# Layer norm shared between three engines, weight slots by filling order, and inputs loaded in order

## The chip, the cores and the metric

One Trainium2 chip, 8 cores. Every core runs the same program on its own share: two context sequences of 256 tokens and one latent sequence of 1024 tokens, 1536 columns. There is no traffic between cores. The time is device microseconds of the slowest core; 3 runs of the kernel before gave 2538.73 to 2541.34, median 2540.03.

## The reference, cut to what matters

```python
for l in range(DEPTH):                                   # 4 layers
    h = x * (1.0 + sc1) + sh1                            # sh, sc, g = split(silu(c) @ w_mod[l] + b_mod[l], 6)
    q, k, v, p = split(h @ w_in[l])                      # 8 query heads, 2 key heads, 512 pooling channels
    mix = concat([attend(q, k, v), pool(p)]) @ w_out[l]  # latent: window of 128 and all context keys, rotary
    x = layer_norm(ALPHA * x + g1 * mix, ln1_g, ln1_b)
    h = x * (1.0 + sc2) + sh2
    u = depthwise_conv3(h @ w_up[l])                     # 2 * 2816 channels
    ff = (silu(u_gate) * u_a) @ w_down[l]
    x = layer_norm(ALPHA * x + g2 * ff, ln2_g, ln2_b)

def layer_norm(x, g, b):                                 # over the 1024 features
    mu = mean(x); var = mean((x - mu) ** 2)
    return (x - mu) * rsqrt(var + eps) * g + b
```

## The kernel before, in words

Everything is kept feature-major: `xT` and `hT` hold 8 chunks of 128 features by 1536 tokens, in f32 and bf16. Tokens 0 to 511 are the context ("P"), 512 to 1535 the latent part ("S"). Five raw engine programs are written out by hand, in program order, with one semaphore for each kind of event; the order of an engine's instructions is the order in the code.

A layer goes through five stages. `stage_a` projects queries, keys and values (the line of `feature_major` is L442 of TensorE's rows) and applies the rotary tables on VectorE; the S part begins at step `K_S`. `stage_b` is attention and pooling. `proj_ln(l, 1)` multiplies with `w_out`, adds the residual and normalises. Then come the FFN's tiles, `up` (L642 for P, L442 for S): 22 pairs of 128 channels, each with a P tile of 16 matmuls and an S tile of 32; `TILES` gives their order, with P three tiles ahead in the first 14 and P just before S in the last 8. After tile 13 `down_a` multiplies the first 14 channel tiles with `w_dna` (24 blocks, P of 14 matmuls and S of 28). `proj_ln(l, 2)` does the other 8 tiles with `w_dnb` and the second norm.

Weights come through a ring of five slots of 1 MB (bf16), filled by GpSimd's DMAs, which cast from f32. `ring_order` lists the pieces: four modulation pieces, `q`, `kv`, `p`, `out` (2), `up` (11), `dna` (4), `dnb` (2), and 12 modulation pieces of the next layer between the tiles, the eighth of them (number 7) behind `down_a`. A planner, `fills`, gives every piece a slot when the program is written: that whose present piece is used up first, by the place in GpSimd's order at which TensorE has passed it (`passed`). GpSimd waits for the old piece's last use and issues the load; what comes later on GpSimd stands behind that wait. In the FFN GpSimd also multiplies the two halves of each tile (`gate`, L355), and applies the norm's gain and shift to `xT` (`affine`, L363).

A norm stage runs over 24 products p: three blocks of 512 tokens (tb 0 is P), 8 feature chunks each. TensorE makes product p (8 matmuls, L625) and, for product p - 3, two matmuls of all ones that add up values and squares over the features (L595, L597). VectorE adds the residual into `xT` (L1024). ScalarE rounds it to bf16 (`ybf`, L796) and squares it (`ysq`, L797). When a block's eight sums are there, ScalarE takes mean and squared mean (`moments`, L779, L780), VectorE the variance (L1008), ScalarE the reciprocal root (`rstd`, L786, L788). VectorE then subtracts the mean (L1035) and multiplies (L1037) chunk by chunk, twelve products behind, and ScalarE writes `hT` for the next stage (`out`, L811). `last_sums` are the sums of the last two products; TensorE does them after the first tile (or after two projections) of the next stage.

At the start SyncE loads the vectors, all of `x` and the rotary tables, while GpSimd loads weights; ScalarE makes all of the first `hT` (L702) before it copies the first queries (L708).

Of the kernel before, what the change touches and what calls it, by code (L numbers as in the profile page):

```python
# [12 lines left out]
D = 1024  # L13
# [5 lines left out]
NS = 5  # L19
# [79 lines left out]
class Homes:  # L99
# [20 lines left out]
    def ended(self, key, name, event):  # L120
        self.ends[key] = (name, event)

    def end(self, key):
        return self.ends.get(key)


EVENTS = ('const', 'vecs', 'constb', 'mod', 'mods', 'coef', 'coefs', 'silu0', 'h0', 'proj', 'rope', 'q32', 'roped', 'rtmp', 'qcopy', 'kvst', 'vcopy',
          'border', 'pp', 'p32', 'psum', 'dT', 'pmap', 'poolT', 'kvout', 'kld', 'vld', 'sinkx', 'kzero', 'vones',
          'score', 'expd', 'masked', 'pv', 'den', 'normd', 'turn', 'turned', 'prod', 'resid', 'ybf', 'ysq', 'sums', 'stat', 'stata', 'cent', 'norm', 'hA', 'xaff', 'yaff',
# [3 lines left out]
def build_once(known):  # L133
# [24 lines left out]
    with ExitStack() as st:  # L158
# [60 lines left out]

        cur[0] = 6144  # L220
# [69 lines left out]
        def _(e):  # L290
            e.dma_start(out=identb[:], in_=ident_d).then_inc(S['constb'].sem, S['constb'].did('ident', 16))
            def fills():
                full = {}
                for key in ring_order():
                    i = len(full) if len(full) < NS else min(range(NS), key=lambda j: places.get(full[j], (0, 0, 0)))
                    full[i] = key
                    before = rings.take(key, [i])
                    yield [places.get(p, (0, 0, -1)) for p in before]
                    for p in before:
                        end = rings.end(p)  # L300
                        if end is not None:
                            e.wait_ge(S[end[0]].sem, S[end[0]].at(end[1]))
# [26 lines left out]
            def borders(l):  # L329
                if l > 0:  # L330
                    e.wait_ge(S['norm'].sem, S['norm'].at((l - 1, 2, 2, 7)))
# [32 lines left out]

            for l in range(DEPTH):
# [37 lines left out]
        def _(e):  # L403
            ctr = [0]

            def claim(t, bb):
                for p in banks.take(t, bb):
                    end = banks.end(p)
                    if end is not None:
                        e.wait_ge(S[end[0]].sem, S[end[0]].at(end[1]))  # L410
# [804 lines left out]
```

## Time and profile before

| what | value |
|---|---|
| median of 3 runs | 2540.03 us |
| the profiled execution | 2538.63 us; span 2537.1 us on the slowest core, and 1.5 us around it |
| spans of the 8 cores | 2524.3 to 2537.1 us |
| granted TensorE clock, mean of a core | 0.942 to 0.945 |
| busy: TensorE, VectorE, ScalarE, GpSimd | 84%, 59%, 47%, 24% |
| chain that ended last | TensorE 62%, VectorE 17%, unexplained issue 7%, ScalarE 6%, DMA 6% |

Busy times are of the slowest core. Matmuls are pipelined and their ends modelled, so a matmul's mean duration is longer than the pitch between two. "Waited for" names what ended an idle stretch, by semaphore events. A granted clock of 1.00 is 2.4 GHz.

### The profile page before, as it was taken

The page shows a single profiled execution, that of the slowest core. Times are in us where ns is not written, and L with a number is a line of the kernel's source. Part 1 is how long each engine was busy: PE and PEld are TensorE (multiplying, and loading weights), DVE is VectorE, ACT ScalarE, POOL GpSimd, SP SyncE. Part 2 cuts the span into 40 slices and gives each one's busy share as a digit, 9 for nine tenths or more (in the row PEclk, how much of TensorE's full clock was granted, in tenths as well). Part 3 has the DMA queues.
Part 4 walks back from the last instruction along what each step waited for, and adds up shares of the span by engine and source line. Part 5 has one row for each costly group of instructions (what it writes and reads, how often), then busy time and mean ns, then how long its engine had stood idle before and what let it go on. Part 6 is the DMA issues. An engine that isn't in the chain of part 4 may idle for free.

```text
span 2537.1 us, 35991 instructions; the slowest of 8 cores (2524.3 to 2537.1 us)
## 1 busy us (share of the span) xinstructions
PE 2137.7 (84%) x12223; PEld 1013.3 (40%) x12432; DVE 1502.1 (59%) x2031; ACT 1190.8 (47%) x1585; POOL 616.9 (24%) x581
## 2 busy tenths in 40 slices
PE   2588899969967989988977798996997788999895
PEld 1244344434434434434433443443443443444342
DVE  0255877237657587515665768741756568872566
ACT  1365754024737565303473675410455567550347
POOL 1021154013023035302203304520310420540220
PEclk9799899989989999999999999998998998999898
DMA  9382156166220015507421112543622101220502
GB/s 185 97 137 47 34 82 96 31 102 108 53 42 18 18 24 98 104 17 133 76 46 34 18 34 36 98 75 64 119 42 46 34 18 34 38 49 5 100 1 100
DMA packets 34128, 158.30 MB, mean 62 GB/s; under 512 B 5664, under 2 KB 11040, under 8 KB 19104
## 3 DMA queue, kind: packets, MB, share of 16 engines
q0 software_dynamic: 23120, 139.50, 31.9%
q1 hardware_dynamic: 10832, 16.49, 2.0%
q8 instruction: 106, 1.74, 0.3%
q14 instruction: 70, 0.57, 0.1%
HBM read 287.08 MB, written 8.39 MB: 116 GB/s over the span
## 4 chain that ended last, share of the span: by engine, by line
PE 62%; DVE 17%; issue 7%; ACT 6%; DMA 6%; SPq 1%; DVEq 0%; POOL 0%; another core or an unknown queue 0%; ACTq 0%; POOLq 0%
PE ps L442 35%; PE ps L642 10%; PE ps L625 7%; DVE xT L1035 4%; DVE xT L1037 3%; PE ps L571 3%; DVE xT L1024 2%; DMA xT<-x_in 2%; DMA ring<-w_up 2%; PE ps L523 2%; ACT U L749 1%; SPq L387 1%; PE ps L433 1%; DMA ring<-w_dna 1%; PE ps L463 1%
## 5 line engine op out<-in xcount | busy, mean ns | idle before, releaser
L442 PE MATMUL ps<-hT,ring 128*128 128x512 bf16 x3128 | 716.2, 386 | 97.4 <-ACT U L708 53.9
L849 ACT ACTIVATE U<-ps,vecs 128x512 f32<-128x512 f32 (+1 forms) x352 | 338.4, 988 | 798.2 <-PE ps L642 504.7
L442 PEld LDWEIGHTS ps<-hT,ring 128*128 128x128 bf16 x3168 | 314.6, 100 | 489.1 <-issue 132.6
L1064 DVE SCALAR_TENSOR_TENSOR U<-ps,vecs,U 128x510 f32<-128x510 f32 (+1 forms) x352 | 356.4, 1012 | 241.1 <-ACT U L849 241.0
L355 POOL TENSOR_TENSOR U<-U 128x512 bf16<-128x512 f32 (+1 forms) x176 | 319.4, 1815 | 661.6 <-ACT U L854 661.6
L625 PE MATMUL ps<-U,ring 128*128 128x512 bf16 x1513 | 375.3, 392 | 19.9 <-DVE U L1066 16.9
L1066 DVE SCALAR_TENSOR_TENSOR U<-ps,vecs,U 128x510 f32<-128x510 f32 (+1 forms) x352 | 357.5, 1016 | 37.0 <-DVE U L1064 0.5
L642 PE MATMUL ps<-hT,ring 128*128 128x512 bf16 x1349 | 316.5, 386 | 48.1 <-DMA ring<-w_up 44.3
L442 PE MATMUL ps<-U,ring 128*128 128x512 bf16 x1317 | 289.8, 379 | 3.6 <-DMA ring<-w_dna 2.2
L625 PEld LDWEIGHTS ps<-U,ring 128*128 128x128 bf16 x1536 | 153.1, 100 | 209.0 <-issue 43.3
L642 PEld LDWEIGHTS ps<-hT,ring 128*128 128x128 bf16 x1408 | 137.3, 99 | 209.3 <-issue 55.7
L1024 DVE SCALAR_TENSOR_TENSOR xT<-ps,coef,xT 128x512 f32<-128x512 f32 x192 | 142.9, 748 | 125.6 <-PE ps L625 117.9
L442 PEld LDWEIGHTS ps<-U,ring 128*128 128x128 bf16 x1344 | 131.1, 98 | 160.8 <-issue 3.6
L1080 DVE SCALAR_TENSOR_TENSOR xT<-ps,coef,xT 128x512 f32<-128x512 f32 (+1 forms) x64 | 65.1, 1017 | 217.9 <-PE ps L442 212.6
L749 ACT ACTIVATE U<-ps 128x1024 bf16<-128x1024 f32 x184 | 181.3, 1024 | 24.0 <-PE ps L523 23.1
L796 ACT CAST U<-xT 128x512 bf16<-128x512 f32 x192 | 117.6, 612 | 129.8 <-DVE xT L1024 116.8
L811 ACT ACTIVATE hT<-xT,coef 128x512 bf16<-128x512 f32 x168 | 135.9, 812 | 70.1 <-DVE xT L1037 68.5
L854 ACT ACTIVATE U<-U 128x512 f32<-128x512 f32 (+1 forms) x176 | 147.1, 836 | 28.0 <-DVE U L1066 28.0
L1035 DVE TENSOR_TENSOR xT<-xT,U 128x512 f32<-128x512 f32 x192 | 131.4, 684 | 39.1 <-ACT U L788 39.1
L1037 DVE TENSOR_TENSOR xT<-xT,U 128x512 f32<-128x512 f32 x192 | 133.0, 692 | 20.1
L304 POOL DMA_DIRECT2D ring<-w_mod x48 | 26.7, 560 | 456.6 <-PE ps L442 198.1
L363 POOL TENSOR_SCALAR xT<-xT,vecs 128x512 f32<-128x512 f32 x168 | 133.0, 797 | 0.9
(89 smaller groups left out, 1743.9 us busy)
## 6 DMA issues: line engine op xcount, KB each, us to landing
ring<-w_mod POOLq DMA_DIRECT2D x48, 1024.0 KB, 11.2
ring<-w_up POOLq DMA_DIRECT2D x44, 1024.0 KB, 10.0
ring<-w_dna POOLq DMA_DIRECT2D x16, 896.0 KB, 9.7
ring<-w_out POOLq DMA_DIRECT2D x8, 1024.0 KB, 8.6
ring<-w_dnb POOLq DMA_DIRECT2D x8, 1024.0 KB, 12.8
y<-xT SPq DMA_DIRECT2D x24, 256.0 KB, 2.0
ring<-w_q POOLq DMA_DIRECT2D x4, 1024.0 KB, 9.6
xT<-x_in SPq DMA_DIRECT2D x8, 512.0 KB, 57.3
```

Source lines behind the costliest of these rows:

```text
L355: e.tensor_tensor(out=mT[:, j % HALF, c0:c0 + n], in0=a_buf[:, 0:n], in1=g_buf[:, 0:n], op=ALU.mult).then_inc(S['gated'].sem, S['gated'].d ...
L442: ins = e.matmul(ps[:, 2 * s + h, :], lhs(k), rhs(k, c0 + h * 512, c0 + (h + 1) * 512), start=k == 0, stop=k == k_n - 1)
L625: ins = e.matmul(ps[:, bk, :], w[:, k, (dc % 4) * 128:(dc % 4 + 1) * 128], rhs, start=k == 0, stop=k == 7)
L642: ins = e.matmul(ps[:, bk, :], w[:, k, o + jj * 128:o + jj * 128 + 128], hT[:, k, 0:512], start=k == 0, stop=k == 7)
L749: e.activation(PT[n % 4], flat(s), AF.Exp, scale=SCALE).then_inc(S['expd'].sem, S['expd'].did((l, n)))
L849: e.activation(buf[:, 0:w], src, AF.Identity, bias=vecs[:, cbc + ch:cbc + ch + 1], scale=vecs[:, cwc + ch:cwc + ch + 1]).then_inc(S['ida'] ...
L854: e.activation(g_buf[:, 0:w], g_buf[:, 0:w], AF.Silu).then_inc(S['silu'].sem, S['silu'].did((l, j, sg)))
L1024: e.scalar_tensor_tensor(out=xv, in0=ps[:, bank(('prod',) + k)[0], :], scalar=cf(l % 2, K_G1P if which == 1 else K_G2P, cond, dc), in1=xv, ...
L1035: e.tensor_tensor(out=xv, in0=xv, in1=lnm[tb % 2], op=ALU.subtract).then_inc(S['cent'].sem, S['cent'].did(k))
L1037: e.tensor_tensor(out=xv, in0=xv, in1=lnq[tb % 2], op=ALU.mult).then_inc(S['norm'].sem, S['norm'].did(k))
L1064: e.scalar_tensor_tensor(out=tv[:, :, 1:L], in0=sv[:, :, 0:L - 1], scalar=vecs[:, c_0:c_0 + 1], in1=tv[:, :, 1:L], op0=ALU.mult, op1=ALU.a ...
L1066: e.scalar_tensor_tensor(out=tv[:, :, 0:L - 1], in0=sv[:, :, 1:L], scalar=vecs[:, c_2:c_2 + 1], in1=tv[:, :, 0:L - 1], op0=ALU.mult, op1=A ...
```

## The change

It has seven parts.

- Ring: the planner breaks ties between slots by which was filled first, not by the lowest number.
- Order of tiles: behind `down_a`, P tiles run one ahead of S (`14P 15P 14S 16P 15S ...`).
- Start: `x` goes from SyncE's queue to GpSimd's, context chunks ahead of `q`, latent ones ahead of `p`, with a wait for latent chunk 5 before `p`; SyncE waits for the fourth modulation piece before the rotary tables. The odd latent chunks of the first `hT` are made by VectorE, and ScalarE's even ones stand behind its copies of the P projections.
- Norm, rounding: `ybf` is written by GpSimd (`round_in`), ScalarE only squares.
- Norm, steps: centring and scaling take two chunks at a time, at the places of `NORM_AT`, one step per product; variance stands ahead of the residual; `rstd` follows `moments` at once. The ones are 1/1024, so sums are means.
- Norm, last block: pairs 1 and 3 are centred by GpSimd, pairs 0 and 2 by VectorE, which then scales all four.
- Norm, last sums: after half of the first up tile (or after the first projection).

```diff
-TILES += [(j, sg) for j in range(HALF, 22) for sg in 'PS']
+TILES += [(HALF, 'P')]
+for j in range(HALF, 22):
+    TILES += ([(j + 1, 'P')] if j < 21 else []) + [(j, 'S')]
...
+NORM_AT = {(p, tb): x for tb in range(2) for p, x in zip(range(8 * tb + 10, 8 * tb + 18), ((kind, j) for j in range(4) for kind in ('cent', 'mul')))}
+POOL_CENT = (1, 3)
...
             def fills():
-                full = {}
-                for key in ring_order():
-                    i = len(full) if len(full) < NS else min(range(NS), key=lambda j: places.get(full[j], (0, 0, 0)))
-                    full[i] = key
+                full, filled = {}, {}
+                for n, key in enumerate(ring_order()):
+                    i = n if n < NS else min(range(NS), key=lambda j: (places.get(full[j], (0, 0, 0)), filled[j]))
+                    full[i], filled[i] = key, n
...
+                    if key == ('q', 0):
+                        load_x('P')
+                    elif key == ('p', 0):
+                        load_x('S')
+                        e.dma_start(out=identb[:], in_=ident_d).then_inc(S['constb'].sem, S['constb'].did('ident', 16))
+                        e.wait_ge(x_ld['S'][5].sem, x_ld['S'][5].at(0))
...
+            def round_in(l, which, p):
+                tb, dc = p // 8, p % 8
+                e.wait_ge(S['resid'].sem, S['resid'].at((l, which, tb, dc)))
+                if p >= 3:
+                    e.wait_ge(S['sums'].sem, S['sums'].at((l, which, p - 3)))
+                e.tensor_copy(ybf[p % 3], xT[:, dc, tb * 512:(tb + 1) * 512]).then_inc(S['ybf'].sem, S['ybf'].did((l, which, p)))
+
+            def proj_ln(l, which):
+                for p in range(NP):
+                    round_in(l, which, p)
+                e.wait_ge(S['stata'].sem, S['stata'].at((l, which, 2, 'mean')))
+                e.wait_ge(S['ysq'].sem, S['ysq'].at((l, which, NP - 1)))
+                for j in POOL_CENT:
+                    xv = xT[:, 2 * j:2 * j + 2, 1024:1536]
+                    e.tensor_tensor(out=xv, in0=xv, in1=lnm[0].unsqueeze(1).to_broadcast([128, 2, 512]), op=ALU.subtract).then_inc(S['centp'].sem, S['centp'].did((l, which, j)))
...
                 masks(l)
+                proj_ln(l, 1)
                 fills_until((l, 1, -1))
...
                         affine(l, 1, i)
+                proj_ln(l, 2)
...
-            for sg in 'PS':
-                c0, n = SEG[sg][:2]
-                for c in range(8):
-                    e.dma_start(out=xT[:, c, c0:c0 + n], in_=x_in[c, :, c0:c0 + n]).then_inc(x_ld[sg][c].sem, x_ld[sg][c].did(0, 16))
+            e.wait_ge(r_ld[3].sem, r_ld[3].at(('mod', 0, 3)))
...
-                        if step == 1 and l > 0:
+                        if step == 0 and l > 0:
                             last_sums(l - 1, 2)
...
+                        if j == 0 and o == 0:
+                            last_sums(l, 1)
...
+                    if l == 0 and n == K_S:
+                        e.activation(sinkx[:], vecs[:, V_SINK:V_SINK + 32], AF.Exp).then_inc(S['sinkx'].sem, S['sinkx'].did(0))
+                        first_h('S', range(0, 8, 2))
...
-                e.activation(lnm[tb % 2], ps[:, s0, :], AF.Identity, scale=1.0 / D).then_inc(S['stata'].sem, S['stata'].did(k + ('mean',)))
-                e.activation(lnq[tb % 2], ps[:, s0, :], AF.Square, scale=1.0 / D).then_inc(S['stata'].sem, S['stata'].did(k + ('square',)))
+                e.activation(lnq[tb % 2], ps[:, s0, :], AF.Square).then_inc(S['stata'].sem, S['stata'].did(k + ('square',)))
+                e.copy(lnm[tb % 2], ps[:, s0, :]).then_inc(S['stata'].sem, S['stata'].did(k + ('mean',)))
...
-            e.memset(ones[:], 1.0)
+            e.memset(ones[:], 1.0 / D)
...
+                if l == 0:
+                    e.wait_ge(S['coef'].sem, S['coef'].at(('start', 0)))
+                    for c in range(1, 8, 2):
+                        e.wait_ge(x_ld['S'][c].sem, x_ld['S'][c].at(0))
+                        e.tensor_scalar(out=hT[:, c, 512:1536], in0=xT[:, c, 512:1536], scalar1=cf(0, K_A1, 1, c), scalar2=cf(0, K_B1, 1, c), op0=ALU.mult, op1=ALU.add).then_inc(S['h0v'].sem, S['h0v'].did(('S', c)))
...
+                e.tensor_tensor(out=xv, in0=xv, in1=over_pair(lnm[tb % 2]), op=ALU.subtract).then_inc(S['cent'].sem, S['cent'].did(k))
...
+                if tb == 2 and j in POOL_CENT:
+                    e.wait_ge(S['centp'].sem, S['centp'].at((l, which, j)))
+                else:
+                    e.wait_ge(S['cent'].sem, S['cent'].at(k))
+                e.tensor_tensor(out=xv, in0=xv, in1=over_pair(lnq[tb % 2]), op=ALU.mult).then_inc(S['norm'].sem, S['norm'].did(k))
...
             def proj_ln(l, which):
-                for p in range(NP + LAG_N):
+                for p in range(NP + 2):
+                    if p in (10, 18):
+                        variance(l, which, (p - 10) // 8)
                     if p < NP:
                         residual(l, which, p)
...
-                    if p in (10, 18):
-                        variance(l, which, (p - 10) // 8)
-                    if p >= LAG_N:
-                        normalised(l, which, p - LAG_N)
-                    if p == NP + 1:
-                        variance(l, which, 2)
+                    normal_steps(l, which, p)
+                variance(l, which, 2)
+                for j in range(4):
+                    if j not in POOL_CENT:
+                        centre(l, which, 2, j)
+                for j in range(4):
+                    scale(l, which, 2, j)
```

The rest of the diff carries a bank's end as a list of events and renames what follows from the parts above.

## Rows read from the trace of the kernel before

**Rows 1.** Waits of TensorE, whole span: us in total, times, longest.

```profile
PE ps L433 <- DMA ring<-w_mod: 63.5, 7, 16.7
PE ps L442 <- ACT U L708: 53.9, 4, 22.3
PE ps L642 <- DMA ring<-w_up: 44.3, 4, 11.5
PE ps L442 <- DVE U L1066: 40.9, 4, 10.5
PE ps L595 <- ACT U L796: 21.1, 18, 2.0
```

**Rows 2.** Waits of TensorE in the first 135 us.

```profile
PE ps L433 <- DMA ring<-w_mod: 35.7, 4, 16.7
```

**Rows 3.** Timeline after `down_a`, layer 0: start, us, engine, [idle before <- releaser].

```profile
513.88 0.53 POOL L304 DMA_DIRECT2D ring<-w_mod  x1 [66.41 <-PE ps L442]
524.61 0.53 POOL L304 DMA_DIRECT2D ring<-w_up  x1 [10.20 <-PE ps L433]
...
523.07 0.99 PE L433 MATMUL ps<-scT,ring 128*128 128x2 bf16 x32 [9.74 <-DMA ring<-w_mod]
535.12 5.74 PE L642 MATMUL ps<-hT,ring 128*128 128x512 bf16 x15 [11.05 <-DMA ring<-w_up]
```

**Rows 4.** Timeline of TensorE, the first latent projection.

```profile
87.71 4.90 PE L442 MATMUL ps<-hT,ring 128*128 128x512 bf16 x11 [22.28 <-ACT U L708]
```

**Rows 5.** Timeline of TensorE after `down_a`, layer 3.

```profile
2363.95 4.00 PE L642 MATMUL ps<-hT,ring 128*128 128x512 bf16 x9 [10.70 <-DMA ring<-w_up]
```

**Rows 6.** Timeline of TensorE, products 21 to 23 of the first norm, layer 0.

```profile
269.33 0.38 PE L595 MATMUL ps<-U,ones 128*128 128x512 bf16 x1 [1.81 <-ACT U L796]
...
270.08 3.51 PE L625 MATMUL ps<-U,ring 128*128 128x512 bf16 x8
...
273.93 1.89 PE L625 MATMUL ps<-U,ring 128*128 128x512 bf16 x8
```

**Rows 7.** DMA queues, first 130 us: packets, MB, share of 16 engines.

```profile
q0 software_dynamic: 2347, 9.69, 45.6%
q1 hardware_dynamic: 4112, 8.62, 21.9%
```

**Rows 8.** Windows, that first product: engines' busy us, then PEclk, DMA share, GB/s.

```profile
270.00:273.40 3.40, 3.40 (x10) 1.23 (x10) 2.48 (x5) 3.23 (x6) 0.00 (x0) 0.53 0.63 130
```

**Rows 9.** Groups by line and shape, whole span: busy us, mean ns.

```profile
L1024 DVE SCALAR_TENSOR_TENSOR xT<-ps,coef,xT 128x512 f32<-128x512 f32 x192 | 142.9, 748 | 125.6 <-PE ps L625 117.9 <-remote 7.7
L945 DVE SCALAR_TENSOR_TENSOR U<-U 128x1024 bf16<-128x1024 f32 x16 | 19.6, 1226 | 1.7
L363 POOL TENSOR_SCALAR xT<-xT,vecs 128x512 f32<-128x512 f32 x168 | 133.0, 797 | 0.9
L355 POOL TENSOR_TENSOR U<-U 128x512 bf16<-128x512 f32 x88 | 111.8, 1270 | 400.7 <-ACT U L854 400.7
L355 POOL TENSOR_TENSOR U<-U 128x1024 bf16<-128x1024 f32 x88 | 207.6, 2359 | 260.8 <-ACT U L854 260.8
L811 ACT ACTIVATE hT<-xT,coef 128x512 bf16<-128x512 f32 x168 | 135.9, 812 | 70.1 <-DVE xT L1037 68.5
```

**Rows 10.** Timeline of VectorE and GpSimd in attention, layer 1.

```profile
783.58 1.22 DVE L934 TENSOR_TENSOR U<-U 128x1037 f32<-128x1037 f32 x1
783.63 2.11 POOL L344 TENSOR_SCALAR_AFFINE_SELECT U<-U 128x1024 bf16<-128x1024 bf16 x1 [1.68 <-ACT U L749]
...
827.34 1.09 POOL L344 TENSOR_SCALAR_AFFINE_SELECT U<-U 128x1024 bf16<-128x1024 bf16 x1 [4.83 <-ACT U L749]
827.62 1.36 DVE L934 TENSOR_TENSOR U<-U 128x514 f32<-128x514 f32 x1
```

**Rows 11.** Timeline at the end of the first norm, layer 0.

```profile
297.01 0.69 DVE L1037 TENSOR_TENSOR xT<-xT,U 128x512 f32<-128x512 f32 x1
300.88 1.44 PE L442 MATMUL ps<-hT,ring 128*128 128x512 bf16 x3 [9.95 <-DVE U L1066]
```

More of the change, by code:

```diff
@@ L218, in up_before, with h0_of @@
             return j - 2 if j > 1 else None
+        def h0_of(sg, c):
+            return 'h0v' if sg == 'S' and c % 2 == 1 else 'h0'
         cur[0] = 6144
@@ L299, in fills @@
                     for p in before:
-                        end = rings.end(p)
-                        if end is not None:
-                            e.wait_ge(S[end[0]].sem, S[end[0]].at(end[1]))
+                        for name, event in rings.end(p):
+                            e.wait_ge(S[name].sem, S[name].at(event))
+                    if key == ('q', 0):
[4 more added lines that the diff above has]
+                        e.wait_ge(x_ld['S'][5].sem, x_ld['S'][5].at(0))
                     src, w = ring_src(key)
@@ L330, in borders @@
                 if l > 0:
-                    e.wait_ge(S['norm'].sem, S['norm'].at((l - 1, 2, 2, 7)))
+                    e.wait_ge(S['norm'].sem, S['norm'].at((l - 1, 2, 2, 3)))
                 for sg in 'PS':
@@ L407, in claim @@
                 for p in banks.take(t, bb):
-                    end = banks.end(p)
-                    if end is not None:
-                        e.wait_ge(S[end[0]].sem, S[end[0]].at(end[1]))
+                    for name, event in banks.end(p):
+                        e.wait_ge(S[name].sem, S[name].at(event))
             def slot(t):
@@ L628, in proj_ln @@
                 for i in range(2):
-                    rings.ended((('out', 'dnb')[which - 1], l, i), 'prod', (l, which, 2, 3 + 4 * i))
+                    rings.ended((('out', 'dnb')[which - 1], l, i), ('prod', (l, which, 2, 3 + 4 * i)))
                     passed[(('out', 'dnb')[which - 1], l, i)] = (l, 1, -1) if which == 1 else (l + 1, 0, -2)
@@ L804, in out @@
                 xv = xT[:, c, c0:c0 + 512]
-                e.wait_ge(S['norm'].sem, S['norm'].at(k))
+                e.wait_ge(S['norm'].sem, S['norm'].at((l, which, tb, c // 2)))
                 if which == 2 and l == DEPTH - 1:
@@ L1007, in variance @@
                 e.wait_ge(S['stata'].sem, S['stata'].at(k + ('square',)))
-                e.scalar_tensor_tensor(out=lnq[tb % 2], in0=ps[:, s1, :], scalar=1.0 / D, in1=lnq[tb % 2], op0=ALU.mult, op1=ALU.subtract).then_inc(S['stat'].sem, S['stat'].did(k))
-                banks.ended(('sums', l, which, tb), 'stat', k)
+                e.tensor_tensor(out=lnq[tb % 2], in0=ps[:, s1, :], in1=lnq[tb % 2], op=ALU.subtract).then_inc(S['stat'].sem, S['stat'].did(k))
+                banks.ended(('sums', l, which, tb), ('stat', k), ('stata', k + ('mean',)))
             def residual(l, which, p):
@@ new lines, in pair_of, with over_pair, centre @@
+            def pair_of(tb, j):
+                return xT[:, 2 * j:2 * j + 2, tb * 512:(tb + 1) * 512]
+            def over_pair(v):
+                return v.unsqueeze(1).to_broadcast([128, 2, 512])
+            def centre(l, which, tb, j):
+                k, xv = (l, which, tb, j), pair_of(tb, j)
+                if j == 0:
+                    e.wait_ge(S['stata'].sem, S['stata'].at((l, which, tb, 'mean')))
+                    e.wait_ge(S['resid'].sem, S['resid'].at((l, which, tb, 7)))
+                    e.wait_ge(S['ybf'].sem, S['ybf'].at((l, which, 8 * tb + 7)))
+                    e.wait_ge(S['ysq'].sem, S['ysq'].at((l, which, 8 * tb + 7)))
+                e.tensor_tensor(out=xv, in0=xv, in1=over_pair(lnm[tb % 2]), op=ALU.subtract).then_inc(S['cent'].sem, S['cent'].did(k))
@@ L1039, in proj_ln, with normal_steps @@
+            def normal_steps(l, which, p):
+                for tb in range(2):
+                    if (p, tb) in NORM_AT:
+                        kind, j = NORM_AT[(p, tb)]
+                        (centre if kind == 'cent' else scale)(l, which, tb, j)
             def proj_ln(l, which):
-                for p in range(NP + LAG_N):
+                for p in range(NP + 2):
+                    if p in (10, 18):
+                        variance(l, which, (p - 10) // 8)
                     if p < NP:
```

105 lines of the change are left out of this document (48 added, 57 removed).

## Prediction

> **What bounds the kernel now.** I read the waits of TensorE first, as it is the engine that the others feed. They [rows 1] fall into four places.
>
> Two are weight loads that come too late. TensorE waits 63.5 us for `w_mod`, of which 35.7 us are the first four pieces at the start [rows 2]; that leaves 27.8 us in three layers. It waits 44.3 us for `w_up`, once in each of the four layers. The timeline of layer 0 [rows 3] shows both right after `down_a`, 9.74 us and 11.05 us. GpSimd's rows say why: its load of that piece stood 66.41 us waiting for TensorE's `down_a` and went out at 513.88, and the next `up` load only at 524.61, after the piece had been used. Following the planner explains it. A slot becomes free at a place in the order, and `up` 6, the four `dna` loads and modulation piece 7 all end at one place. The tie goes to the lowest slot number, so piece 7 is put where `dna` 3 lies, the last of them to end, and `up` 7 where piece 7 lies: two loads one behind the other, in the open. Layer 3 has no piece, and `up` 7 follows `dna` 3 alone.
>
> The third place is the start: the first latent projection begins at 87.71, after 22.28 us of waiting [rows 4], last for a head copy that stands on ScalarE behind the latent `h` chunks, which wait for `x`.
>
> The fourth is the layer norm. In its middle TensorE stops for ScalarE's rounded copy (21.1 us in all), and at its end for the last block: 40.9 us before the FFN in four layers, and 53.9 - 22.3 = 31.6 us at the three changes of layer.
>
> **Ring slots.** With ties broken by filling order I went through the planner again. Piece 7 takes the slot of piece 6, which is free before `down_a`, `up` 7 that of `dna` 0, `up` 8 that of `dna` 1. `dna` 0 ends a third of the way into `down_a` (8 of 24 half blocks), and the load of `up` 7 took 10.5 us from issue to use [rows 3], so all are there some 30 us early. The waits of 27.8 + 44.3 = 72.1 us go. TensorE also restarts slowly: 15 matmuls in 5.74 us [rows 3] and nine in 4.00 [rows 5], where eight at full clock take 1.89 [rows 6], so 3.5 and 2.1 would do: some 2 us lost in each of four layers. Together 80 us. What is late next: piece 10 now waits for `up` 7 and its last tile's gate. By 0.216 us a matmul it is wanted 47 us after `down_a` and that tile's matmuls end at 25; with 10.5 to land it is in time if the gate lags by less than 11 us. I count nothing; each us more would show in three layers.
>
> **P tiles one ahead behind `down_a`.** The number of PSUM slots taken is unchanged, so the last S tile still ends in the bank of the second norm's first product, and that wait stays. Zero, hidden under the S tiles' matmuls.
>
> **Start.** In the first 130 us the software queue moved 9.69 MB in 45.6% of the engines' time and the hardware queue 8.62 MB in 21.9% [rows 7]: 6.1 and 3.3 us per MB, and 88 us in all, so the engines are full until the last `x` lands at about 83. Ahead of it went everything, also `p`, two modulation pieces and small loads, 3.4 MB written by casting loads. The change puts these behind `x` (`p` waits for latent chunk 5): 3.4 x 6.1 = 21 us. Head copies now stand before the latent chunks and VectorE takes half of those, worth 1 to 2 us more. I take 22. Moved past: `q` stands behind the context `x` on GpSimd's queue and lands at about 43, eight us before it is used now; SyncE's rope tables stand behind its wait for the fourth piece, GpSimd's pool weights and cached keys behind that for chunk 5; they are used 10 to 40 us later than they land, and past that cover would cost what they are late. No row shows f32 on the software queue. At the hardware queue's price the 22 stand; at the cast price 6.3 MB of `x` cost 2.8 us/MB more, 17 us, and 5 are left. I take the former, since a cast reads twice the bytes that it writes, and 6.1 is about twice 3.3. The Trainium skill (DMA: Bandwidth & Descriptors, "SWDGE vs HWDGE vs iDMA") sends plain transfers to the hardware queues; that speaks against this move, and the fixed 2 us a transfer of its "Anatomy of one DMA — SWDGE (gpsimd) path", were none overlapped, would take 32 us for 16 of them and make the start a loss of 10. The full engines of [rows 7] leave no room for such gaps on the casting loads.
>
> **Middle of the layer norm.** ScalarE loses the copies, GpSimd gains 192. The nearest one-input row is 0.80 us, the two-input one 1.27 [rows 9]; I take 0.8. VectorE's step over two chunks is 1.23 us by the nearest 128x1024 row. So VectorE needs 0.75 + 1.23 + 0.1 = 2.08 us per product, where TensorE takes 2.16 with its sums (8 + 2 matmuls at 0.216). Copy and step get in each other's way: an affine select of 1.09 us lasts 2.11 when it starts behind VectorE's addition, and an addition of 514 columns, 0.7 us free, lasts 1.36 behind the select [rows 10]. Each waits for the other's end. But the residual reads PSUM, so the copy fits beside the next residual, and as sums lag by three products, a step of delay is covered. TensorE's hiccup goes: the wait, and then a first product of 3.51 us instead of 1.89 [rows 6] while the granted clock is 0.53 [rows 8], near the lower level of 1.2 GHz. Eight times 1.62 is 13, with the 21.1 of waiting 34 us. Variance now stands ahead of a residual and puts VectorE 1.5 us late at product 18, so I keep 30. Bounds: 34, and a loss if the copy is dearer (rival 3).
>
> **End of the layer norm.** In layer 0 the last product ends at 275.8 [rows 6], VectorE's last scaling at 297.7, and TensorE resumes at 300.88, 25 us after the product [rows 11]. Now sums come one or two us earlier, after half an up tile. VectorE finishes block 1 (three pair steps, 3.7 us) and the variance; then come centrings, 2 x 1.23 there and 2 x 2.36 on GpSimd (the gate's 1024 row), and four scalings, 4.9. If both engines centre freely, scaling starts 7.9 us after the product and ends at 12.9; ScalarE's eight `hT` (0.81 each) with the tile's two reads end at 17, and TensorE resumes near 18: a gain of 7, and about 1 of clock. If they exclude each other, the centrings take 4.7 + 2.5 in a row, scaling ends at 17.6, `hT` at 22, and TensorE resumes at 22.8: a gain of 2.3, at a change of layer 1.9. I take exclusion, since [rows 10] are the nearest (VectorE with two SBUF inputs, GpSimd reading SBUF): 4 x 2.3 + 3 x 1.9 + 2.4 at the end of layer 3 = 17 us. Free it would be 4 x 8 + 3 x 8 + 7 = 63. The Trainium skill (SBUF — State Buffer, "Who interferes with whom") makes it a rule for any such pair: whichever starts first has the shared port for its whole instruction. By it the sum is the 17, and sharing the centring buys nothing that VectorE alone would not.
>
> GpSimd's queue: behind its copies now stand the FFN's loads of piece 0 and `up` 3. They go out now after products 19 and 23 and then after the last centring, some 18 and 10 us later, for use in tiles S1 and P6, over 30 us after the norm; that covers them, and without it up to 10 us per layer would show. The pool weights, cached keys and affines of the next layer stand there too, under stage A. The constants 1/D cost nothing.
>
> **Sum.** 80 + 22 + 30 + 17 = 149 us off the profiled execution's 2538.6 gives 2389.6. The runs' median lies 1.4 above that execution: 2391.
>
> **Rivals.**
> 1. The last block's centrings overlap after all: 46 us more, 2345. Against it [rows 10]; for it, that no row has GpSimd's two-input form beside such a VectorE step. 0.15.
> 2. `x` on the software queue costs the cast price: 17 us less, 2408. 0.20. (The skill's DMA page, above, would put it later still.)
> 3. GpSimd's copy is as dear as 1.27: with the step 2.5 us, above TensorE's 2.16, in 14 products of each norm. 8 x 14 x 0.34 = 38, and the 30 are lost: 2459. 0.10.
> 4. The ring change doesn't do what it says, because GpSimd, in order, stands at another wait until `down_a` is over: 2391 + 80 = 2471. 0.04.
> 5. Slower than before: the copy becomes the bound of the whole norm. Beyond 0.93 us each of the 112 copies beside a step costs TensorE its excess. With the 30 lost, 119 us more eat the gain, 1.06 a copy: it decides from 2.0 us on. At GpSimd's dearest row, 2.36, it is about 2391 + 30 + 112 x 1.43 + 80 x 0.2 = 2597. The one-input row is far below. 0.04.
>
> My forecast has 0.47. The range 2340 to 2440 takes in the first two rivals and leaves 0.18 out. About 0.2% is what a measurement of this kernel tells from no change: 0.96 faster, 0.01 within, 0.03 slower, splitting rival 5 about its point.
>
> **What would show it.** Right: no wait for `w_mod` or `w_up` after `down_a`; the first latent projection near 65; no wait for a rounded copy above 1 us; pair steps of 1.23 us, longer where a copy runs; in the last block GpSimd's and VectorE's centrings never at once, and TensorE still idle 5 us or so before the first S tile. Wrong: a wait for piece 10, copies over 1 us, products of the norm further apart than 2.2 us, or `x` landing after 70.

## The result and the profile after

The changed kernel takes 2379.65 us (median), against 2539.53 for the kernel before in the same runs: ratio 0.9363, 95% interval 0.9342 to 0.9383. The forecast was 2391 (2340 to 2440). A time is the median of all runs of a kernel; its ratio leaves out the runs in which the four cores of one die ran longer at a lower granted clock (without these the medians here are lower by at most 2.2 us), and where a kernel below has no ratio, too few other runs were left and their times are given singly.

The profiled execution took 2377.66 us, span 2376.1 on the slowest core. By marks in TensorE's timeline (starts and ends of the norms' products and of `down_a`, resumptions) the 161.0 us between the two spans divide so:

| stretch | before | after | difference | forecast |
|---|---|---|---|---|
| start to the first latent projection | 87.71 | 71.24 | -16.5 | -22 |
| products of the norm, eight stages | 454.4 | 420.1 | -34.4 | -30 |
| last product to resuming, seven norms, and to the end of the span in the eighth | 198.5 | 165.9 | -32.6 | -17 |
| end of `down_a` to tile `14P`, and from there to the second norm, four layers | 441.1 | 360.4 | -80.7 | -80 |
| all the rest | | | +3.2 | 0 |

TensorE's waits (us in total, times, longest) answer [rows 1, 2]; `feature_major` is now L472, products L655.

```profile
PE ps L463 <- DMA ring<-w_mod: 30.0, 4, 13.3
...
PE ps L472 <- DVE U L1123: 23.1, 4, 5.8
...
PE ps L472 <- ACT hT L843: 18.5, 3, 6.2
PE ps L655 <- DVE U L1123: 16.9, 4, 4.2
```

The `w_mod` waits are the four pieces of the start; none is left after `down_a`, and `w_up` has no row. What is left at the end of a norm is the pair L1123 and L843. The wait of the second norm's first product for its bank is still there (16.9).

The timeline around `down_a`, layer 0, answers [rows 3] (start, us, engine, then [idle before <- releaser]).

```profile
424.35 0.54 POOL L320 DMA_DIRECT2D ring<-w_mod  x1
441.90 0.53 POOL L320 DMA_DIRECT2D ring<-w_up  x1 [17.01 <-PE ps L472]
...
489.54 0.94 PE L463 MATMUL ps<-scT,ring 128*128 128x2 bf16 x32
490.34 7.07 PE L672 MATMUL ps<-hT,ring 128*128 128x512 bf16 x32
```

The loads of piece 7 and of `up` 7 go out 65 and 48 us ahead of their use, while `down_a` runs; the 32 matmuls of the next two tiles take 7.07 us at a granted clock of 1.00, so the slow restart is gone as well.

The start, ScalarE, VectorE and TensorE, answers [rows 4].

```profile
64.12 0.59 ACT L773 CAST U<-ps 128x512 bf16<-128x512 f32 x1
64.21 0.97 DVE L1002 TENSOR_SCALAR hT<-xT,coef 128x1024 bf16<-128x1024 f32 x1 [1.81 <-DMA xT<-x_in]
64.73 1.28 ACT L750 ACT_TABLE_LOAD   x1
66.02 0.23 ACT L750 ACTIVATE sinkx<-vecs 128x32 f32<-128x32 f32 x1
66.16 4.62 ACT L733 ACTIVATE hT<-xT,coef 128x1024 bf16<-128x1024 f32 x4
71.24 5.28 PE L472 MATMUL ps<-hT,ring 128*128 128x512 bf16 x12 [8.12 <-ACT hT L733]
```

The last `x` landed at 64.2, which answers rival 2: in the first 130 us the software queue moved 18.34 MB in 74.3% of the engines' time and the hardware queue 2.33 MB in 6.3%, 5.3 us per MB on the software queue where [rows 7] gave 6.1. That queue mixes casting and plain loads; the latent `x` alone, 4.19 MB, landed between 51.2 us, where `kv` had landed, and 64.1, which is 3.1 us per MB. But TensorE waits for ScalarE's four chunks, which stand behind its copies of the P projections (the last is L773) and a table load.

The groups of the new instructions (us busy, mean ns) answer [rows 9].

```profile
L386 POOL CAST U<-xT 128x512 bf16<-128x512 f32 x192 | 203.3, 1059 | 234.6 <-DVE xT L1059 233.8 <-PE ps L627 0.7
L395 POOL TENSOR_TENSOR xT<-xT,U 128x1024 f32<-128x1024 f32 x16 | 46.3, 2915 | 16.9 <-ACT U L814 16.9
```
```profile
L1075 DVE TENSOR_TENSOR xT<-xT,U 128x1024 f32<-128x1024 f32 x80 | 129.6, 1627 | 0.0
L1085 DVE TENSOR_TENSOR xT<-xT,U 128x1024 f32<-128x1024 f32 x96 | 115.2, 1219 | 3.0 <-ACT U L822 2.2
```

Scaling (L1085) has VectorE's free duration, 1.22 us. Centring, the same form, is dearer by 0.41 in the mean: of the ten in a norm seven keep 1.22, the one beside GpSimd's last copy takes 1.63, and the two of the last block 2.78 and 3.36. GpSimd's copy takes 0.61 us in a norm's first ten products, where no step runs, and 1.41 beside a step.

The end of the first norm, layer 0, answers [rows 11]; the last product's sums aside, the products end at 255.8.

```profile
260.51 5.79 POOL L395 TENSOR_TENSOR xT<-xT,U 128x1024 f32<-128x1024 f32 x2 [2.12 <-ACT U L814]
261.32 6.07 DVE L1075 TENSOR_TENSOR xT<-xT,U 128x1024 f32<-128x1024 f32 x2
267.31 4.62 DVE L1085 TENSOR_TENSOR xT<-xT,U 128x1024 f32<-128x1024 f32 x4
268.62 4.34 ACT L843 ACTIVATE hT<-xT,coef 128x512 bf16<-128x512 f32 x6 [4.27 <-DVE xT L1085]
276.98 3.57 PE L472 MATMUL ps<-hT,ring 128*128 128x512 bf16 x8 [5.76 <-DVE U L1123]
```

Two centrings of VectorE last 6.07 us while GpSimd's two last 5.79, 6.9 from the first start to the last end: about what 2 x 2.36 and 2 x 1.22 make in a row (7.2). Each of VectorE's ends 1.1 us behind one of GpSimd's, and GpSimd's second ends 2.2 us behind VectorE's first: the rows overlap, but the work is done in turns.

### The profile page after: what moved, and what is told of

It is laid out like the page before. It is cut to its first block, busy times and chain, and to the rows that moved or that the text cites. A ratio compares the mean times of both kernels' runs of the same rounds, so it can differ in the third digit from the quotient of the medians.

```text
span 2376.1 us, 36364 instructions; the slowest of 8 cores (2367.6 to 2376.1 us)
## 1 busy us (share of the span) xinstructions
PE 2141.1 (90%) x12432; PEld 1011.9 (43%) x12432; DVE 1493.3 (63%) x1827; ACT 1079.8 (45%) x1389; POOL 874.7 (37%) x805
## 4 chain that ended last, share of the span: by engine, by line
PE 76%; DVE 10%; issue 6%; ACT 4%; DMA 3%; POOL 1%; DVEq 0%; ACTq 0%; POOLq 0%
PE ps L472 38%; PE ps L655 15%; PE ps L672 11%; PE ps L601 3%; PE ps L625 2%; PE ps L627 2%; DMA ring<-w_q 2%; PE ps L553 1%; PE ps L463 1%; DVE U L965 1%; PE ps L493 1%; DMA ring<-w_dna 1%; DVE U L984 1%; PE ps L572 1%; DVE U L986 1%
## 5 line engine op out<-in xcount | busy, mean ns | idle before, releaser
L472 PE MATMUL ps<-hT,ring 128*128 128x512 bf16 x3168 | 720.5, 387 | 49.7 <-DVE U L1123 23.1
L880 ACT ACTIVATE U<-ps,vecs 128x1024 f32<-128x1024 f32 (+1 forms) x352 | 338.7, 989 | 721.2 <-PE ps L672 426.9
L371 POOL TENSOR_TENSOR U<-U 128x1024 bf16<-128x1024 f32 (+1 forms) x176 | 319.3, 1814 | 561.4 <-ACT U L885 561.4
L472 PEld LDWEIGHTS ps<-hT,ring 128*128 128x128 bf16 x3168 | 314.6, 100 | 446.0 <-issue 89.8
L1121 DVE SCALAR_TENSOR_TENSOR U<-ps,vecs,U 128x1023 f32<-128x1023 f32 (+1 forms) x352 | 356.3, 1012 | 195.6 <-ACT U L880 195.6
L655 PE MATMUL ps<-U,ring 128*128 128x512 bf16 x1536 | 374.9, 390 | 17.4 <-DVE U L1123 16.9
L1123 DVE SCALAR_TENSOR_TENSOR U<-ps,vecs,U 128x1023 f32<-128x1023 f32 (+1 forms) x352 | 357.4, 1015 | 37.4 <-DVE U L1121 0.9
L472 PE MATMUL ps<-U,ring 128*128 128x512 bf16 x1344 | 291.2, 379 | 2.3 <-DMA ring<-w_dna 2.3
L386 POOL CAST U<-xT 128x512 bf16<-128x512 f32 x192 | 203.3, 1059 | 234.6 <-DVE xT L1059 233.8
L655 PEld LDWEIGHTS ps<-U,ring 128*128 128x128 bf16 x1536 | 153.2, 100 | 210.1 <-issue 39.7
L829 ACT ACTIVATE U<-xT 128x512 bf16<-128x512 f32 x192 | 120.2, 628 | 211.1 <-DVE xT L1059 211.1
L472 PEld LDWEIGHTS ps<-U,ring 128*128 128x128 bf16 x1344 | 131.0, 98 | 160.9 <-issue 3.7
L885 ACT ACTIVATE U<-U 128x1024 f32<-128x1024 f32 (+1 forms) x176 | 147.3, 837 | 25.1 <-DVE U L1123 25.1
L843 ACT ACTIVATE hT<-xT,coef 128x512 bf16<-128x512 f32 x168 | 129.4, 802 | 29.9 <-DVE xT L1085 29.9
L360 POOL TENSOR_SCALAR_AFFINE_SELECT U<-U 128x1024 bf16<-128x1024 bf16 x56 | 78.4, 1400 | 175.0 <-ACT U L783 175.0
L1075 DVE TENSOR_TENSOR xT<-xT,U 128x1024 f32<-128x1024 f32 x80 | 129.6, 1627 | 0.0
```

What stands on the lines that cost most here:

```text
L371: e.tensor_tensor(out=mT[:, j % HALF, c0:c0 + n], in0=a_buf[:, 0:n], in1=g_buf[:, 0:n], op=ALU.mult).then_inc(S['gated'].sem, S['gated'].d ...
L386: e.tensor_copy(ybf[p % 3], xT[:, dc, tb * 512:(tb + 1) * 512]).then_inc(S['ybf'].sem, S['ybf'].did((l, which, p)))
L472: ins = e.matmul(ps[:, 2 * s + h, :], lhs(k), rhs(k, c0 + h * 512, c0 + (h + 1) * 512), start=k == 0, stop=k == k_n - 1)
L655: ins = e.matmul(ps[:, bk, :], w[:, k, (dc % 4) * 128:(dc % 4 + 1) * 128], rhs, start=k == 0, stop=k == 7)
L880: e.activation(buf[:, 0:w], src, AF.Identity, bias=vecs[:, cbc + ch:cbc + ch + 1], scale=vecs[:, cwc + ch:cwc + ch + 1]).then_inc(S['ida'] ...
L885: e.activation(g_buf[:, 0:w], g_buf[:, 0:w], AF.Silu).then_inc(S['silu'].sem, S['silu'].did((l, j, sg)))
```

## The experiments

Each is an edit of the changed kernel, but for the second, which is one of the kernel before.

**The old tie rule.**

```diff
-i = n if n < NS else min(range(NS), key=lambda j: (places.get(full[j], (0, 0, 0)), filled[j]))
+i = n if n < NS else min(range(NS), key=lambda j: places.get(full[j], (0, 0, 0)))
```

> The changed kernel with the old tie rule of the ring (lowest slot number), all else kept. If the tie rule alone removed the waits after down_a: about 2380 + 80 = 2460 us, with waits of 9 to 10 us for the eighth modulation piece and about 11 us for the next up load back in the trace. Rival, that the new order of tiles or GpSimd's new order did it: within 10 us of 2380 and no such waits.

Measured: 2445.86 us, ratio 0.9617 (0.9598 to 0.9636), 66 us above the changed kernel; 67.9 of the 80.7 us behind `down_a` are back. TensorE's waits:

```profile
PE ps L463 <- DMA ring<-w_mod: 57.7, 7, 13.3
PE ps L672 <- DMA ring<-w_up: 33.9, 3, 11.9
```

Both waits are back in three layers, but `w_up` not in layer 3. With the new order of tiles the old rule puts layer 3's `up` 7 where `dna` 1 lies instead of `dna` 3, by the planner followed: there either edit removes the stall, which is why the 80 us that were expected are not all back.

**The new tie rule alone, in the kernel before.**

```diff
-i = len(full) if len(full) < NS else min(range(NS), key=lambda j: places.get(full[j], (0, 0, 0)))
+i = n if n < NS else min(range(NS), key=lambda j: (places.get(full[j], (0, 0, 0)), filled[j]))
```

> The kernel before with the new tie rule alone. If the four places add up: 2540 - 80 = 2460 us, no wait after down_a, and the layer norm's hiccups (21 us of waiting for the rounded copy) and tails (about 10 us each) as before. Rival, that the gain needs the other parts (one tile ahead, the copies off ScalarE): 2500 us or more.

Measured: 2462.90 us, ratio 0.9688 (0.9669 to 0.9707), 78 us below the kernel before. From the end of `down_a` to the second norm it needs 91.1 us in three layers and 87.1 in the fourth, and the changed kernel needs the same: the order of tiles adds nothing once the ties are broken so. The other waits stay where [rows 1] have them (53.4, 40.3 and 20.6 us, and `w_mod` with the 35.8 of the start).

**Rounded copies back on ScalarE.**

```diff
-                for p in range(NP):
-                    round_in(l, which, p)
...
+                e.copy(ybf[p % 3], xT[:, dc, tb * 512:(tb + 1) * 512]).then_inc(S['ybf'].sem, S['ybf'].did((l, which, p)))
```

> The changed kernel with the rounded copies back on ScalarE (192 copies of 0.6 us), all else kept. Theory A, the prediction's: ScalarE's copies make TensorE stop in the middle of the norm, so up to 34 us come back, 2400 to 2414, with 15 to 21 us of waiting for the copy. Theory B, the order of the steps (variance ahead, two chunks a step, twelve instructions less) removed the stops, and the copies only shift load: 2380 to 2390, with waits of under 5 us in all; by B some us may come back at the end of each norm, where ScalarE then rounds and squares the last product one after the other.

Measured: 2386.42 us, ratio 0.9391 (0.9369 to 0.9414): 7 us, of which 5.5 in the products (425.6). That is theory B's range. TensorE waits 2.9 us for the copies in the whole span, at most 0.9 at a time. The move of the copies to GpSimd is not what removed the hiccup.

**Steps of one chunk in blocks 0 and 1.** The same work, two instructions of 512 columns at the place of each one.

```diff
+                if tb < 2:
+                    e.tensor_tensor(out=xv[:, 0], in0=xv[:, 0], in1=lnm[tb % 2], op=ALU.subtract)
+                    e.tensor_tensor(out=xv[:, 1], in0=xv[:, 1], in1=lnm[tb % 2], op=ALU.subtract).then_inc(S['cent'].sem, S['cent'].did(k))
+                    return
```

> In blocks 0 and 1 each step over two chunks becomes two instructions of 512 columns at the same place; copies stay on GpSimd, order unchanged. Theory A (the steps over two chunks removed TensorE's hiccups): VectorE needs 0.75 + 2 x 0.69 = 2.13 us and the fixed gaps a product, about TensorE's 2.16, and the eight norms' 24 products go back towards 57 us from 52.4: 20 to 34 us more, ratio 0.945 to 0.950. Rival B (the order of variance, rstd and squares did it): within 8 us of the changed kernel, ratio below 0.940.

Measured: 2402.12 us, ratio 0.9456 (0.9440 to 0.9473), the number of theory A. The stages say otherwise: the products cost only 6.6 us more (426.7), the ends of seven norms 17.8 (161.9 after 144.0). The groups of the scalings, first and second of a pair:

```profile
L1090 DVE TENSOR_TENSOR xT<-xT,U 128x512 f32<-128x512 f32 x64 | 43.4, 678 | 1.1
...
L1091 DVE TENSOR_TENSOR xT<-xT,U 128x512 f32<-128x512 f32 x64 | 66.7, 1042 | 0.0
```

The first has its free duration, the second waits 0.36 us in the mean: GpSimd's copy gets in between the two. VectorE takes up the last block's variance 7.3 us after the last product instead of 4.9, and the end of the norm is late by it.

**Steps of one chunk and copies on ScalarE**, the two edits above together, so that of the middle's edits the order is left, with the places of the steps (two centrings at one product, two scalings at the next, from product 10 on) and the square taken ahead of the mean.

> Steps of one chunk in blocks 0 and 1, and the rounded copies back on ScalarE; of the middle's three edits only the new order (variance ahead of the residual, rstd at once) is left. VectorE then needs about 2.06 us a product, as in the kernel before, where it never caught up what the variance's wait cost. Theory A (slack of the two-chunk steps): the products of a norm go back to 56 us or more from 52.4, 25 to 35 us in eight norms, and with a later end 2405 to 2430, ratio 0.948 to 0.957. Rival B (the order alone removed the hiccup): products stay within 1.5 us of 52.5 and the whole within 2385 to 2400, ratio below 0.945.

Measured: 2381.35 us, ratio 0.9378 (0.9363 to 0.9393); products 424.7, ends 144.1. Theory B. Within 2 us this is the changed kernel: copies on GpSimd and steps over two chunks buy next to nothing together, and a step of one chunk costs only where GpSimd's copies are.

**The old order, copies and steps kept.**

```diff
-                    if p in (10, 18):
-                        variance(l, which, (p - 10) // 8)
                     if p < NP:
                         residual(l, which, p)
+                    if p in (10, 18):
+                        variance(l, which, (p - 10) // 8)
```

In ScalarE's program `moments` likewise goes behind `square_in`, and `rstd` to p = 11 and 19.

> The old order inside the norm (variance behind the residual, rstd one product later, squares ahead of the moments), with copies on GpSimd and steps over two chunks kept. Theory A (slack): VectorE's 1.97 us a product catches up, products stay near 52.5, within 8 us of the changed kernel, ratio below 0.940. Rival B (order): the eight products go back towards 56, 20 to 30 us more, ratio 0.945 to 0.949.

Measured: 2448.22 us, ratio 0.9636 (0.9618 to 0.9653), 69 us more: the products take 485.9 after 420.1, the ends of seven norms 149.4 after 144.0. Theory B, and beyond its number. TensorE's waits for the copy, then layer 0's first norm, VectorE and TensorE:

```profile
PE ps L625 <- POOL U L386: 49.4, 21, 3.6
```

```profile
251.12 0.69 DVE L1044 TENSOR_TENSOR U<-ps,U 128x512 f32<-128x512 f32 x1 [1.37 <-ACT U L813]
252.16 1.23 DVE L1076 TENSOR_TENSOR xT<-xT,U 128x1024 f32<-128x1024 f32 x1 [0.34 <-issue]
...
256.33 1.23 DVE L1086 TENSOR_TENSOR xT<-xT,U 128x1024 f32<-128x1024 f32 x1 [2.28 <-ACT U L822]
```
```profile
259.97 0.38 PE L625 MATMUL ps<-U,ones 128*128 128x512 bf16 x1 [2.58 <-POOL U L386]
```

VectorE stops twice, at the variance and at the first scaling; TensorE's sums stop after it. The kernel before has the same two stops, at its variance and at a centring behind which the residuals queue (VectorE, layer 0, rows not shown so far):

```profile
265.68 0.69 DVE L1008 SCALAR_TENSOR_TENSOR U<-ps,U 128x512 f32<-128x512 f32 x1 [2.37 <-ACT U L780]
...
271.30 0.69 DVE L1035 TENSOR_TENSOR xT<-xT,U 128x512 f32<-128x512 f32 x1 [0.81 <-ACT U L788]
```

In the changed kernel one short one is left, and the scaling waits for nothing:

```profile
245.91 0.69 DVE L1043 TENSOR_TENSOR U<-ps,U 128x512 f32<-128x512 f32 x1 [0.93 <-ACT U L813]
...
248.97 1.21 DVE L1085 TENSOR_TENSOR xT<-xT,U 128x1024 f32<-128x1024 f32 x1
```

The old order is worse here than in the kernel before (485.9 against 454.4): the stop behind `rstd` is 2.28 us here and 0.81 there, where the steps begin at product 12 instead of 10. So the 69 us are what the old order costs with these places, not what the new one gained. The three moves of the order (variance ahead of the residual, `moments` ahead of the square, `rstd` at once) were undone together only, and no run has them alone in the kernel before.

**The old order and copies on ScalarE.**

> The old order and the copies back on ScalarE; of the middle's three edits only the steps over two chunks are left. Theory A (slack): VectorE needs 1.79 us a product and catches up within four products, so 5 to 15 us above the changed kernel, ratio 0.939 to 0.943. Rival B (order, or the copies on GpSimd, does it when the other is absent): the hiccup returns in full, 34 us more, ratio 0.95.

Measured: 2446.29 us, ratio 0.9630 (0.9615 to 0.9645), products 487.3. Rival B, twice its number: with steps over two chunks and the old order the hiccup is there on whichever engine the copies are.

**`x` back on SyncE's queue at once, with no wait in either queue.**

```diff
-                        load_x('P')
...
-                        load_x('S')
...
-                        e.wait_ge(x_ld['S'][5].sem, x_ld['S'][5].at(0))
...
-            e.wait_ge(r_ld[3].sem, r_ld[3].at(('mod', 0, 3)))
+            for sg in 'PS':
+                c0, n = SEG[sg][:2]
+                for c in range(8):
+                    e.dma_start(out=xT[:, c, c0:c0 + n], in_=x_in[c, :, c0:c0 + n]).then_inc(x_ld[sg][c].sem, x_ld[sg][c].did(0, 16))
```

> The changed kernel with x back on SyncE's queue, issued at once; ScalarE's and VectorE's order for the first h is kept. If the loads ahead of x set the start: the last x lands at about 83, the first latent projection begins at 85 to 88 and not at 71, and the time is 2380 + 14 to 17 = 2394 to 2397. Rival, that the order of the first h on ScalarE and VectorE gave the gain: begins at 71 to 75, under 2384.

Measured: one run, 2388.79 us, 11.1 us above the changed kernel's profiled one. The first latent projection begins at 85.06, after 19.95 us of waiting, 13.8 later than in the changed kernel; the last chunk of `x` lands at 83.8. The mark is where the first theory had it; the time lies between the two theories. Of the 13.8 us 12.5 are left at the first norm, as a later wait of 2.30 us in the projections is gone. With one run the size is uncertain by a few us, the mark in the timeline is plain. The edit undoes two things at once, the queue and the order of the loads: `x` on SyncE's queue with `p` held back behind it was not run.

**All latent chunks of the first `hT` on VectorE.**

```diff
-                        first_h('S', range(0, 8, 2))
...
-                    for c in range(1, 8, 2):
+                    for c in range(8):
```

> All eight latent chunks of the first h on VectorE, none on ScalarE. Theory A (the start ends with ScalarE's four chunks, which stand behind the copies of the P projections and a table load, not with the last x, which landed near 64): the first latent projection begins near 66 instead of 71.2, 5 us less, about 2375, ratio near 0.935. Rival B (x or the weight loads set it): within 1 us of the changed kernel, 2380, ratio 0.9365.

Measured: 2372.32 and 2375.08 us, two runs. VectorE and TensorE:

```profile
64.25 0.81 DVE L1001 TENSOR_SCALAR hT<-xT,coef 128x1024 bf16<-128x1024 f32 x1 [0.49 <-DMA xT<-x_in]
```
```profile
65.80 8.08 PE L472 MATMUL ps<-hT,ring 128*128 128x512 bf16 x31 [4.25 <-DVE hT L1001]
```

Theory A: 65.80 instead of 71.24, and now it is the last `x` that ends the wait.

**The last block's centrings all on VectorE.**

```diff
-POOL_CENT = (1, 3)
+POOL_CENT = ()
```

> The last block's four centrings all on VectorE. Theory A (the engines exclude each other at SBUF, so sharing buys nothing): in the changed kernel GpSimd's two centrings took 5.79 us and VectorE's two 6.07 us over the same stretch, where four of VectorE's at its free rate of about 1.22 us are 4.9; scalings end about 1 us earlier in each of eight norms, so some 8 us less, about 2372, ratio near 0.934; each VectorE centring of this block near 1.22 us instead of 3.0. Rival B (sharing gains): two more VectorE steps of 1.22 us stand on the path in each of eight norms, about 20 us more, 2399, ratio near 0.945.

Measured: 2363.72 us, ratio 0.9302 (0.9284 to 0.9320), 16 us below the changed kernel. VectorE at the end of the first norm, layer 0:

```profile
261.53 4.62 DVE L1075 TENSOR_TENSOR xT<-xT,U 128x1024 f32<-128x1024 f32 x4
...
266.07 4.62 DVE L1085 TENSOR_TENSOR xT<-xT,U 128x1024 f32<-128x1024 f32 x4
```

Theory A, and more than its size: four centrings of one engine take 4.62 us where two and two shared took 6.07, TensorE resumes 1.45 us earlier in each of seven norms, and with the end of the eighth that is 11.5 us where 8 were expected. The rest of the 16 is in the products (2.9) and the start (1.3), where nothing in these rows ties it to the edit.

**Both of these.**

> Both edits, centring on VectorE alone and the latent chunks on VectorE: theories A of both add up, 13 us less than the changed kernel, about 2366, ratio 0.9315. If only one holds, 2372 to 2375; if neither, 2380 to 2400.

Measured: 2360.60 us, ratio 0.9285 (0.9269 to 0.9301): 19 us below the changed kernel. Both theories hold, and the total is below the 2366 expected since the centrings gave more than their 8; it is 3 us below the centrings alone, with intervals that overlap. Here the last `x` landed 1.5 us later than in the run with the chunks alone, and the first latent projection began at 67.30.

**ScalarE reads the first up tile ahead of the last block's `hT`**, on top of both. With the centrings on VectorE, ScalarE stood idle for 2.82 us ahead of the last block's `hT`, and the reads came after the sixth of its chunks.

```diff
-                    elif p == NP + 9:
+                    elif p == NP + 3:
```

> Both edits of the fastest run so far (centring on VectorE, latent chunks on VectorE), and ScalarE reads the first up tile (or copies the first two heads) ahead of the last block's hT chunks instead of between them, in the 2.8 us in which it waits for the scaling. Theory A: TensorE resumes 1.8 us earlier in four norms and 1.2 us earlier at three changes of layer, 11 us in all, 2349.5, ratio near 0.924. Rival B (the first S tile then waits for the next thing behind, the last hT chunk or the next P tile's bank): under 3 us, ratio 0.927 to 0.929.

Measured: 2346.50 us, ratio 0.9235 (0.9215 to 0.9255), the fastest here and better than both kernels. ScalarE and TensorE:

```profile
258.42 1.42 ACT L879 ACTIVATE U<-ps,vecs 128x512 f32<-128x512 f32 x2
...
261.33 5.75 ACT L842 ACTIVATE hT<-xT,coef 128x512 bf16<-128x512 f32 x8 [1.49 <-DVE xT L1084]
```
```profile
267.81 2.53 PE L472 MATMUL ps<-hT,ring 128*128 128x512 bf16 x11 [2.42 <-DVE U L1122]
```

The ends of seven norms take 123.4 us instead of 133.8 with both edits alone: 1.9 us in each of four norms and 1.0 at three changes of layer, as expected. The time fell by 14 us and not by 11; 1.7 of the rest are at the start, which this edit does not touch (65.61 against 67.30).

## Why the prediction held, and where it did not

- **Ring: right.** 80.7 us against 80. Both places went, in all layers; the late loads were the tie rule's doing, which the rule alone shows (78 us). Nothing took their place: no wait for piece 10. Rival 4 falls.
- **P tiles one ahead: right at zero** beside the new tie rule, and the bank wait of the second norm stayed. The one thing overlooked is that by the planner this edit alone would have freed layer 3, as the run with the old ties has it.
- **Start: the place right, the term too large.** 16.5 us against 22. `x` landed at 64, at about the price that [rows 7] have for the hardware queue (3.1 against 3.3 us per MB), and undoing its move costs 13.8 us at the first latent projection. What failed is the step after it: the forecast gave TensorE its first latent matmul as soon as `x` was there. ScalarE's four chunks, 4.62 us, stood behind the copies of the P projections and behind a table load of 1.28 us, and that sets 71.24; with all chunks on VectorE it is 65.80. The P copies were late in their turn: `q`, forecast for 43, landed at 47.4, and TensorE's first query began behind it, at 48.44. Rival 2 falls. The Trainium skill (DMA: Bandwidth & Descriptors, "SWDGE vs HWDGE vs iDMA") sends a plain transfer like `x` to a hardware queue. The run that had it there was the slower one, but it gave up the order of the loads as well, so what the queue by itself does to the time is not shown.
- **Middle of the norm: size right, reason wrong.** 34.4 us against 30. The step that failed is the hiccup's cause. The forecast saw ScalarE's late copy in [rows 1, 6] and credited the copies' move to GpSimd and the steps over two chunks, and booked the variance's new place as a loss of 1.5 us at product 18. The runs show the reverse: undoing the copies costs 7 us, undoing copies and steps 2, undoing the order 69. With copies and steps undone the products still take 424.7 us where the kernel before took 454.4, so the order, at these places of the steps, is enough for 29.7 of the 34.4 us. The copy was late because VectorE stood: its variance waited for ScalarE's square of the mean, which stood behind ScalarE's work on product 18, which waited for VectorE's residual; then a centring waited for `rstd`, behind product 19 in the same way. The releaser that the view of waits names was the last link of that chain, not its cause.
- **GpSimd's copy: the duration wrong, the consequence right.** Taken at 0.8 us; 0.61 alone and 1.41 beside a step. Rival 3 priced 1.27 at 38 us and that did not come: the copy waits for VectorE's step and then runs beside the residual, VectorE's steps in the products keep 1.22, and products stay 2.16 us apart (52.4 over 24 is 2.18). Rival 5 falls with it. Copies over 1 us, which the forecast named as a sign of being wrong, are there and cost next to nothing: in the whole span TensorE waits for them twice, 0.15 us and 1.57, the longer one behind the last product of the eighth norm, where no other work is left. It is the copy that is longer beside a step, and not, as forecast, the step.
- **End of the norm: mechanism right, term mis-sized.** 32.6 us against 17. The engines do exclude each other (6.07 us for two centrings of 1.22), and rival 1 falls: VectorE alone brings the ends of the eight norms 11.5 us earlier. The Trainium skill (SBUF — State Buffer, "Who interferes with whom") has such a pair exclude each other, and this trace agrees. What was off is where the chain stands: scaling was to end 17.6 us after the last product and ended at 16.1, since GpSimd began its centrings 0.8 us before VectorE, as soon as the mean was there, and the four took 6.1 us behind the variance instead of 7.2. TensorE resumed at 21.1 instead of 22.8, and at a change of layer it gained 4.2 us in the mean instead of 1.9. Over eight norms that is the 16 us by which this term was too small. The change also moved ScalarE's reads of the next stage's first tile from behind the fourth chunk of the last block's `hT` to behind the sixth, which the list of its parts leaves out. No run undoes that alone; the last experiment shows that their place matters (10 us).

So the total came within 0.5% (2377.7 for the profiled execution, 2389.6 forecast), and that was in part luck: a start that was 5.5 us too good and 3.2 us lost elsewhere stood against terms that were too small by 16, 4 and 1, and the size of the middle came out of a reason that was upside down.

## What to carry to other kernels

Where an engine waits for a copy, follow the copy's own engine back until no wait is left: here two engines waited for each other in program order, and moving three calls ahead of the work that queues behind them was worth more than moving work to another engine. Split work over VectorE and GpSimd only after a row shows that the two forms run at the same time. In a planner, a tie is a choice: break it by what ends first, which was here the piece that was filled first.

## What the runs showed of the hardware

- Two instructions of VectorE with both inputs in SBUF lost more beside GpSimd than one of twice the size: its copy slips in between (678 and 1042 ns for 512 columns each, 1219 for 1024 at once), and takes mostly 0.88 us there instead of 1.41.
- TensorE came back from a wait at different clocks. In layer 0, after 5.76 us of waiting in the changed kernel, eight matmuls took 3.57 us; after 2.42 us in the fastest one, eleven took 2.53. The windows (us, busy of the five engines with counts, then PEclk, DMA share, GB/s) of the first 3.5 us, changed kernel and fastest kernel:

```profile
277.00:280.50 3.50, 3.50 (x9) 1.30 (x10) 2.64 (x4) 1.94 (x3) 1.38 (x2) 0.50 0.98 143
```
```profile
267.80:271.30 3.50, 3.50 (x17) 1.61 (x18) 2.90 (x4) 2.52 (x3) 0.80 (x1) 1.00 0.61 126
```

The granted clock is 0.50, the level of 1.2 GHz, in the one, and 1.00 in the other. It did not stay so in the other three layers of the fastest kernel: after the same wait TensorE resumed at 1.00 and fell to 0.50 within the tile, whose 32 matmuls took 8.75 us where layer 0 took 7.07 and the changed kernel 9.3 to 9.5. TensorE in layer 0 and in a later layer of the fastest kernel:

```profile
267.81 7.07 PE L472 MATMUL ps<-hT,ring 128*128 128x512 bf16 x32 [2.42 <-DVE U L1122]
276.06 3.61 PE L672 MATMUL ps<-hT,ring 128*128 128x512 bf16 x16 [1.19 <-DVE U L1122]
```
```profile
1408.41 8.75 PE L472 MATMUL ps<-hT,ring 128*128 128x512 bf16 x32 [2.43 <-DVE U L1122]
```

Little of it reached the kernel's time. In layer 0 TensorE then waits 1.19 us for VectorE, and from the resumption to `down_a` the fastest kernel takes 138.7 us in three layers and 132.9 in the last, the changed kernel 139.1 to 139.3 and 133.6: 0.4 to 0.7 us a layer, beside the 3.3 by which the norm's end is shorter.
